# Expert SwiGLU: overflow products in pairs of blocks, with a semaphore of their own for the raw weight buffers

### What does this kernel compute?

```python
def _moe(h, w_router, w_gu, w_down):
    logits = jnp.einsum('bld,de->ble', h, w_router, preferred_element_type=jnp.float32)
    top_v, top_i = lax.top_k(logits, TOP_K)
    gates = jax.nn.softmax(top_v, axis=-1)
    comb = jnp.sum(jax.nn.one_hot(top_i, N_EXPERTS, dtype=jnp.float32) * gates[..., None], axis=-2)
    comb = comb.astype(h.dtype)
    out = jnp.zeros_like(h)
    for e in range(N_EXPERTS):
        out = out + comb[..., e:e + 1] * _swiglu(h, w_gu[e], w_down[e])
    return out
...
def _swiglu(h, w_gu, w_down):
    g, u = jnp.split(h @ w_gu, 2, axis=-1)
    return (jax.nn.silu(g) * u) @ w_down
```

### Which lines change?

With `more`, two blocks' full products are issued back to back, and then the overflow products of both. `pe_used` is now given right after a block's full products and frees only the converted buffers. A new semaphore, `raw_used`, frees the raw buffer: after the overflow products of a block, or, in an expert without them, after the first matmul of the block that reads `wlo`. ScalarE and VectorE wait for `raw_used` ahead of reading overflow results. In every expert, VectorE's product of the overflow slice, and with it the signal `e_gu` that TensorE's transposes wait for, moves from before the next conversion to behind it. The semaphore `zeroed` is merged into `pad_z`.

```diff
--- before.py
+++ after.py
@@ -416,8 +416,8 @@
         ft_hi = sem("ft_hi")
         ft_lo = sem("ft_lo")
         m_ld = [sem(f"m_ld{i}") for i in range(RM)]
-        zeroed = sem("zeroed")
         zero_out = sem("zero_out")
+        raw_used = sem("raw_used")
         disp = sem("disp")
         xr_in = sem("xr_in")
         xro_in = sem("xro_in")
@@ -668,12 +668,12 @@
                 for s, g, j0, nb, o, n in FF_PH:
                     rows = BLK // n
                     for i in range(nb):
-                        sp.wait_ge(pe_used, e * EB + (B_MOE + HL + j0 + i + 1 - RM))
+                        sp.wait_ge(raw_used, e * EB + (j0 + i + 1))
                         sp.dma_start(moe_raw(j0 + i).rearrange("p (k n) -> p k n", n=n),
                                      gu[:, i * rows:(i + 1) * rows, g * FF + o:g * FF + o + n])\
                             .then_inc(m_ld[(j0 + i) % RM], 16)
                 for j in range(DB):
-                    sp.wait_ge(pe_used, e * EB + (B_MOE + HL + GB + j + 1 - RM))
+                    sp.wait_ge(raw_used, e * EB + (GB + j + 1))
                     sp.dma_start(moe_raw(GB + j), down[j * P:(j + 1) * P, :]).then_inc(m_ld[(GB + j) % RM], 16)
 
 
@@ -727,8 +727,8 @@
                                    up[DH * u:DH * (u + 1), d, :, :]).then_inc(stored, 16)
 
             pool.wait_ge(nsq, 2 * T)
-            nc.gpsimd.memset(h[:, 0, :], 0.0).then_inc(zeroed, 1)
-            pool.wait_ge(zeroed, 1)
+            nc.gpsimd.memset(h[:, 0, :], 0.0).then_inc(pad_z, 1)
+            pool.wait_ge(pad_z, 3)
             for e in range(E):
                 pool.dma_start(rows_in[e * PITCH:e * PITCH + P, :], h[:, 0, :]).then_inc(zero_out, 16)
                 pool.dma_start(rows_in[e * PITCH + P:e * PITCH + CAP, :], h[0:OV, 0, :]).then_inc(zero_out, 16)
@@ -1223,37 +1223,43 @@
                 def low_part(b):
                     pe.wait_ge(lo_done, e * EB + (B_MOE + b + 1 + RAW))
 
-                for s, g, j0, nb, o, n in FF_PH:
+                def up_block(s, g, j0, i, n):
                     rows = BLK // n
-                    for i in range(nb):
-                        b = j0 + i
-                        begin(b)
-                        for kk in range(rows):
-                            k = i * rows + kk
-                            if k == 0 and s:
-                                pe.wait_ge(e_gu if g else e_sg, e * NS + s)
-                            w_hi = moe_cols(whi, b, n)[:, kk, :]
-                            nc.tensor.matmul(ps[:, g, 0:n], eT_hi[:, k, :], w_hi, start=(k == 0), stop=False)
-                            nc.tensor.matmul(ps[:, g, 0:n], eT_lo[:, k, :], w_hi, start=False, stop=False)
-                        low_part(b)
-                        for kk in range(rows):
-                            k = i * rows + kk
-                            mm = nc.tensor.matmul(ps[:, g, 0:n], eT_hi[:, k, :], moe_cols(wlo, b, n)[:, kk, :],
-                                                  start=False, stop=(k == KD - 1))
-                        if more:
-                            if b == 0:
-                                pe.wait_ge(go_ev, e + 1)
-                                pe.wait_ge(yo_ev, e + 1)
-                            if g and s and not i:
-                                pe.wait_ge(e_fhi, e * NS + s)
-                            for kk in range(rows):
-                                k = i * rows + kk
-                                for q in range(GROUPS[n]):
-                                    c = kk * n + q * P
-                                    mm = nc.tensor.matmul(ps[q * OV:(q + 1) * OV, 2 + g, 0:P], oT[:, k, :],
-                                                          moe_raw(b)[:, c:c + P], start=(k == 0), stop=(k == KD - 1))
-                        mm.then_inc(pe_used, 1)
-                for j in range(DB):
+                    b = j0 + i
+                    begin(b)
+                    for kk in range(rows):
+                        k = i * rows + kk
+                        if k == 0 and s:
+                            pe.wait_ge(e_gu if g else e_sg, e * NS + s)
+                        w_hi = moe_cols(whi, b, n)[:, kk, :]
+                        nc.tensor.matmul(ps[:, g, 0:n], eT_hi[:, k, :], w_hi, start=(k == 0), stop=False)
+                        nc.tensor.matmul(ps[:, g, 0:n], eT_lo[:, k, :], w_hi, start=False, stop=False)
+                    low_part(b)
+                    for kk in range(rows):
+                        k = i * rows + kk
+                        mm = nc.tensor.matmul(ps[:, g, 0:n], eT_hi[:, k, :], moe_cols(wlo, b, n)[:, kk, :],
+                                              start=False, stop=(k == KD - 1))
+                        if kk == 0 and not more:
+                            mm.then_inc(raw_used, 1)
+                    mm.then_inc(pe_used, 1)
+
+                def up_over(s, g, j0, i, n):
+                    rows = BLK // n
+                    b = j0 + i
+                    if b == 0:
+                        pe.wait_ge(go_ev, e + 1)
+                        pe.wait_ge(yo_ev, e + 1)
+                    if g and s and not i:
+                        pe.wait_ge(e_fhi, e * NS + s)
+                    for kk in range(rows):
+                        k = i * rows + kk
+                        for q in range(GROUPS[n]):
+                            c = kk * n + q * P
+                            mm = nc.tensor.matmul(ps[q * OV:(q + 1) * OV, 2 + g, 0:P], oT[:, k, :],
+                                                  moe_raw(b)[:, c:c + P], start=(k == 0), stop=(k == KD - 1))
+                    mm.then_inc(raw_used, 1)
+
+                def down_block(j):
                     b = GB + j
                     begin(b)
                     if j == 0:
@@ -1271,12 +1277,30 @@
                     for half in range(2):
                         mm = nc.tensor.matmul(ps[:, 4 + half, :], eF_hi[:, j, :], w_lo[:, half, :], start=False,
                                               stop=(j == DB - 1))
+                        if half == 0 and not more:
+                            mm.then_inc(raw_used, 1)
+                    mm.then_inc(pe_used, 1)
+
+                def down_over(j):
+                    for q in range(4):
+                        mm = nc.tensor.matmul(ps[q * OV:(q + 1) * OV, 2, 0:2 * P], oF[:, j, :],
+                                              moe_raw(GB + j)[:, q * 2 * P:(q + 1) * 2 * P], start=(j == 0),
+                                              stop=(j == DB - 1))
+                    mm.then_inc(raw_used, 1)
+
+                for s, g, j0, nb, o, n in FF_PH:
+                    for i0 in range(0, nb, 2):
+                        for i in (i0, i0 + 1):
+                            up_block(s, g, j0, i, n)
+                        if more:
+                            for i in (i0, i0 + 1):
+                                up_over(s, g, j0, i, n)
+                for j0 in range(0, DB, 2):
+                    for j in (j0, j0 + 1):
+                        down_block(j)
                     if more:
-                        for q in range(4):
-                            mm = nc.tensor.matmul(ps[q * OV:(q + 1) * OV, 2, 0:2 * P], oF[:, j, :],
-                                                  moe_raw(b)[:, q * 2 * P:(q + 1) * 2 * P], start=(j == 0),
-                                                  stop=(j == DB - 1))
-                    mm.then_inc(pe_used, 1)
+                        for j in (j0, j0 + 1):
+                            down_over(j)
 
             def extra(e, p):
 
@@ -1643,6 +1667,7 @@
             def take_over(e):
 
                 act.wait_ge(pe_used, B_MOE + HL + e * EB)
+                act.wait_ge(raw_used, RM + e * EB)
                 if e > 1:
                     act.wait_ge(yo_out, 64 * (e - 1))
                 nc.scalar.activation(yo[:, :], ps[:, 2, 0:2 * P], ACT.Copy).then_inc(yo_ev, 1)
@@ -1687,6 +1712,7 @@
                         s, n = G_END[b], WIDTH[G_END[b]]
                         act.wait_ge(pe_used, B_MOE + e * EB + b + 1 + HL)
                         nc.scalar.activation(eg[:, 0:n], ps[:, 0, 0:n], ACT.Silu)
+                        act.wait_ge(raw_used, RM + e * EB + b)
                         nc.scalar.activation(og[:, :], ps[:, 2, 0:P], ACT.Silu).then_inc(e_sg, 1)
                     if b == Y_LAST and e:
                         take_y(e)
@@ -2173,8 +2199,10 @@
                         dve.wait_ge(pe_used, B_MOE + e * EB + b + HL)
                         dve.wait_ge(e_sg, e * NS + s + 1)
                         nc.vector.tensor_tensor(eg[:, 0:n], eg[:, 0:n], ps[:, 1, 0:n], ALU.mult)
+                    conv(e * EB + b + HL)
+                    if b in U_END:
+                        dve.wait_ge(raw_used, RM + e * EB + b)
                         nc.vector.tensor_tensor(og[:, :], og[:, :], ps[:, 3, 0:P], ALU.mult).then_inc(e_gu, 1)
-                    conv(e * EB + b + HL)
                     if b in EXPERT_TURN:
```

(1 more changed line is left out.)

### What did one profiled run look like?

One profiled execution on the slowest core, in us unless ns is written; L12 is line 12 of the kernel. 1 busy time (PEld: TensorE's weight loads), 2 busy tenths in 40 slices (PEclk: granted clock), 3 DMA queues, 4 the chain that ended last, 5 costly groups with the idle time before them and its releaser, 6 DMA issues.

```text
span 1787.6 us, 26716 instructions
## 1 busy us (share of the span) xinstructions
PE 1654.3 (93%) x10020; PEld 1273.0 (71%) x10021; DVE 1101.1 (62%) x1373; ACT 980.1 (55%) x1395; POOL 145.2 (8%) x222
## 2 busy tenths in 40 slices
PE   4999898999999798998799999999999999999990
PEld 2678467888888686567666566678888888888870
DVE  2344665343432633863466566579998989899983
ACT  3343444333322433653455455578888888888871
POOL 3000003000000600600200000000000000000002
PEclk8999999999999899999999999999999999999995
DMA  9764546844333543933387787799999999999973
GB/s 323 242 218 139 188 132 216 295 124 130 118 120 116 141 131 114 295 135 141 131 276 229 242 247 241 236 311 381 381 387 375 388 373 386 384 377 372 384 265 122
DMA packets 190687, 438.12 MB, mean 245 GB/s; under 512 B 15472, under 2 KB 34992, under 8 KB 190560
## 3 DMA queue, kind: packets, MB, share of 16 engines
q1 hardware_dynamic: 176640, 394.31, 64.0%
q0 software_dynamic: 13920, 42.03, 7.1%
HBM read 411.19 MB, written 25.11 MB: 244 GB/s over the span
## 4 chain that ended last, share of the span: by engine, by line
PE 88%; DVE 5%; DMA 3%; ACT 2%; issue 1%; POOL 1%; DVEq 0%; ACTq 0%; POOLq 0%
PE ps L534 10%; PE ps L1236 10%; PE ps L536 10%; PE ps L535 10%; PE ps L1237 9%; PE ps L1241 9%; PE ps L1268 5%; PE ps L1269 5%; PE ps L1272 5%; PE ps L1253 3%; PE ps L833 2%; PE ps L1276 1%; PE ps L871 1%; PE ps L1207 1%; DMA rawb<-in_ev_w_in 1%
## 5 line engine op out<-in xcount | busy, mean ns | idle before, releaser
L507 DVE TENSOR_TENSOR wlo<-rawb,whi 128x1024 fp32r<-128x1024 f32 x288 | 346.2, 1224 | 97.8 <-ACT whi L503 96.6
L503 ACT ACTIVATE whi<-rawb 128x1024 fp32r<-128x1024 f32 x288 | 303.4, 1061 | 117.4 <-PE ps L1253 44.8
L484 DVE TENSOR_TENSOR wlo<-rawb,whi 128x1024 fp32r<-128x1024 f32 x128 | 158.1, 1236 | 307.0 <-ACT whi L479 306.3
L507 DVE TENSOR_TENSOR wlo<-rawx,whi 128x1024 fp32r<-128x1024 f32 x240 | 288.5, 1223 | 74.1 <-ACT whi L503 73.0
L479 ACT ACTIVATE whi<-rawb 128x1024 fp32r<-128x1024 f32 x128 | 135.6, 1060 | 322.4 <-PE ps L536 266.2
L503 ACT ACTIVATE whi<-rawx 128x1024 fp32r<-128x1024 f32 x240 | 252.8, 1061 | 95.6 <-PE ps L1253 34.4
L1236 PE MATMUL ps<-whi,eT_hi 128*128 128x512 f32 (+1 forms) x768 | 293.8, 388 | 3.4 <-DVE eT_lo L2316 1.8
L1237 PE MATMUL ps<-whi,eT_lo 128*128 128x512 f32 (+1 forms) x768 | 282.3, 373 | 0.0
L534 PE MATMUL ps<-whi,hT_hi 128*128 128x512 f32 (+1 forms) x672 | 260.3, 387 | 10.6 <-DVE hT_lo L1867 10.4
L535 PE MATMUL ps<-wlo,hT_hi 128*128 128x512 f32 (+1 forms) x672 | 255.4, 380 | 0.0
L536 PE MATMUL ps<-whi,hT_lo 128*128 128x512 f32 (+1 forms) x672 | 255.4, 380 | 0.0
(11 more groups left out here) (297 smaller groups left out, 1855.1 us busy)
## 6 DMA issues: line engine op xcount, KB each, us to landing
rawb<-in_od_moe_w_gu SPq DMA_DIRECT2D x192, 512.0 KB, 7.4
rawx<-in_od_moe_w_gu SPq DMA_DIRECT2D x160, 512.0 KB, 7.5
rawb<-in_mod_w SPq DMA_DIRECT2D x96, 512.0 KB, 6.5
rawb<-in_od_moe_w_down SPq DMA_DIRECT2D x96, 512.0 KB, 5.7
rawx<-in_od_moe_w_down SPq DMA_DIRECT2D x80, 512.0 KB, 5.5
rawb<-in_ev_ffn_w_gu SPq DMA_DIRECT2D x44, 512.0 KB, 3.7
rawb<-in_od_w_qkv SPq DMA_DIRECT2D x24, 512.0 KB, 3.6
rawb<-in_ev_w_in SPq DMA_DIRECT2D x22, 512.0 KB, 4.8
```

The costliest lines, as they stand in the source:

```text
L484: nc.vector.tensor_tensor(wlo[:, r, :], rawb[:, s, :], whi[:, r, :].bitcast(F32), ALU.subtract).then_inc(lo_done, 1)
L503: nc.scalar.activation(whi[:, moe_slot(i), :], moe_raw(j), ACT.Copy).then_inc(hi_done, 1)
L507: nc.vector.tensor_tensor(wlo[:, moe_slot(i), :], moe_raw(i % EB), whi[:, moe_slot(i), :].bitcast(F32), ALU.subtract).then_inc(lo_done, 1)
```

### What were the times without the change?

| | before |
|---|---|
| median of 3 runs (lowest to highest) | 1793.78 us (1789.72 to 1796.93) |
| profiled execution, time and span | 1789.38 us, 1787.6 us |
| TensorE busy over the span | 1654.3 us (93%) |
| VectorE, ScalarE busy | 1101.1 us (62%), 980.1 us (55%) |
| chain that ended last, TensorE's share | 88% |
| overflow matmul records of gate and up (L1253) | 1408, first at 876.2 us, last at 1124.9 us |
| overflow matmul records of down (L1276) | 352, first at 975.8 us, last at 1173.6 us |
| one conversion of a block, ScalarE L503, VectorE L507 | 1.06 us, 1.22 us |
| VectorE's product of a 512-column slice, L2175, and of its overflow, L2176 | 0.64 us, 0.28 us |

### What was predicted before the run?

The prediction took TensorE to bound both kinds of expert. It summed 24.4 us from fewer width changes less 2.5 us of stalls to about 22 us, forecasting 1772 us, range 1765 to 1784.

### Did it help?

Run time went down by 0.83%.

The changed kernel takes 1779.11 us (median of 6 runs, 1774.9 to 1783.16) beside 1795.32 us before (6 runs, 1789.72 to 1801.77): ratio 0.9917, 95% interval 0.9896 to 0.9937. The span of the profiled execution falls from 1787.6 to 1774.8 us.

The account below looks back on a forecast made before the run.

Parts of the forecast that it names:

- fewer changes of matmul width: Experts 0 and 1, TensorE: pairing halves the changes between 128-wide and 32-wide products, 66 fewer at 0.37 us, 24.4 us gained.
- VectorE's later overflow product: Light experts: the product behind a conversion stalls the last full slice's transposes some 0.4 us each, about 2.5 us in all.
- The buffers: Within experts: converted buffers come free earlier, conversions get about a microsecond more, and loads have about 1.97 us a block.
- The forecast's own two terms: Whole kernel: 24.4 us gained from fewer width changes, less 2.5 us of stalls in light experts, about 22 us.

### Why was the prediction right in direction, and 7 us too low?

The kernel was forecast at 1772 us, 22 us faster, and came to 1779.11 us beside 1795.32, which is 16.2 us faster by the medians (11 to 19 us by the 95% interval) and 12.8 us by the spans of the two profiled executions. The profiled one of the kernel before was a fast one, 1789.38 us. Of the 7 us, 1.5 is that the kernel before came to 1795.32 us and not to the 1793.78 us that the forecast started from; the rest is gain that did not come. Within the trace the balance closes.

**Main cause of the gain: fewer changes of matmul width.** The forecast said that of the 0.80 us an overflow group adds to a block, about 0.37 us is the change between 128-wide and 32-wide products, and that pairing saves 66 of them in experts 0 and 1: 24.4 us. Right, at 0.35 us each. Expert 0 shrank by 9.83 us although its end has 1.37 us more idle time and 0.37 us more for slower transposes of `xro` (0.98 us to the next matmul in place of 0.61): 11.57 us for 33 changes. Expert 1 shrank by 7.37 us despite 1.54 us more idle time and 2.61 us of lower clock in its first pair (6.56 us in place of 3.95): 11.52 us. Together 23.1 us. Three kernels show that it is the count of changes. With the buffers freed early but the overflow products behind every single block the kernel took 1798.34 us, ratio 1.0012, and nothing was left of the gain. In pairs an overflow group without a change takes 0.47 us. With the overflow products in groups of four, 15 changes fewer in expert 0 than with pairs gave 5.13 us more from its blocks, 0.34 us each. The two kinds of product differ in more than width: the full ones have rounded operands, the overflow ones plain float32 in four groups of 32 columns. Which of these the 0.35 us belongs to, no run separates. The Trainium skill, TensorEngine Tiling (Array Packing), section Key Properties, says that changing the tiling mode drains TensorE; the trace agrees as far as it shows, with the weight loader standing still for 0.36 us ahead of and 0.20 us behind each such group. A drain itself has no row.

**VectorE's later overflow product: right.** The forecast put a stall of about 0.4 us into each light expert, 2.5 us in all, since the transposes of the last full slice come two blocks behind its end. A light expert took 94.87 us in place of 94.35 from expert 3 on, 0.52 us, 3.1 us over six; with the product back ahead of the conversion it took 94.35 us again.

**The buffers: right.** The forecast said that neither the converted nor the raw buffers would hold TensorE up within an expert. In the changed kernel TensorE has no wait for a conversion in any expert.

**The step that was missing: the ends of experts 0 and 1.** The forecast counted blocks and took the passage from one expert to the next as unchanged. There TensorE's instruction queue makes a jump of 3.74 to 4.11 us, in both kernels, and the matmuls issued ahead of it hide part of it: the next matmul starts 0.37 us (behind expert 0) or 0.46 to 0.51 us (behind expert 1) after the jump's end in all six kernels. Before, the tail was one block's 8 short overflow records behind long full ones, and the jump began 2.77 us ahead of the last matmul's end; now it is 16 short records, and the jump begins 1.05 us ahead. The idle time grew from 1.71 to 3.08 us and from 1.61 to 3.15 us, 2.9 us together. Behind these gaps the granted clock was at 1.2 GHz, which cost another 4.4 us (0.37 and 2.61 us as above, and 1.38 us in expert 2, whose first two blocks took 4.19 us in place of 2.81). With the last pair's overflow products put ahead of its full ones, the jump began 3.50 us ahead of the end, the idle times fell to 2.15 and 1.98 us, and the expert part took 3.5 us less. That was less than the 9 us that I expected of it, since the jump itself then took 5.27 us, and the clock fell all the same.

Sum: 23.1 less 3.1, less 2.9, less 4.4 is 12.7 us; the expert part shrank by 866.47 - 853.81 = 12.7 us. The forecast's own two terms leave 20.0 us, close to its 22; the 7.3 us at two jumps are what it lacked.

The Trainium skill, Runtime: NRT & Kernel Launch, section Instruction fetch mechanics, says that instructions are prefetched in sequence and that a taken branch to a place outside what is loaded stalls until that has been fetched by DMA. The trace agrees: each jump out of experts 0 and 1 holds one instruction packet of 16 KB and ends 1.35 to 1.47 us behind that packet, while the test at the head of a light expert, which only leads on, lasts 0.07 to 0.08 us. Not every jump stalls: the test ahead of expert 1, which leads to instructions kept apart too, took 0.25 us. The jump took 5.27 us with the overflow products first and 6.40 to 7.35 us in groups of four because its packet started late, 2.9 us and 4.0 to 5.0 us behind the jump's start, against 1.2 to 1.8 us before and after the change. Both kernels had heavier loads in the 3 us ahead of the jump (309 to 343 GB/s, against 209 to 227). That the loads hold the packet up is argued; no run varied the loads alone.

### What carries over to other kernels?

Price a small matmul of another tile width by two terms, its own work (here 0.47 us) and the change there and back (here 0.35 us), and batch small ones between the large ones until buffers forbid it. Then look at the end of the body: what stands ahead of a taken jump should be the instructions that run longest, since a tail of short ones hides less of it, and the gap may cost a second time through the clock. Look for the jump's instruction packet among the loads too: here the jump was longest where most loads were in flight. A signal that the next stage waits for goes ahead of work that has slack, even where the product looks unimportant.

### What did the runs show of the hardware?

- Going from full 128-wide products to the 32-wide float32 ones and back costs 0.34 to 0.35 us, in three counts of 33, 33 and 15 changes.
- A jump into or out of an expert that holds one 16 KB instruction packet of TensorE's lasts 3.4 to 7.4 us in these kernels and ends 1.3 to 1.5 us behind the packet. Out of experts 0 and 1 it begins 1.05 us ahead of the end of the matmuls with 16 short overflow records at the tail, 2.77 us with 8 of them behind full ones, 3.50 to 3.79 us with full matmuls.
- The granted clock fell to 1.2 GHz around some short idle stretches: behind 1.61, 1.71 and 1.93 us of idle time it stayed at 2.4 GHz, behind 3.08 and 3.15 us the next full matmuls started 0.42 us apart in place of 0.23. With 1.98 and 2.15 us of idle time behind two full blocks it fell too, about a microsecond after the matmuls had begun again.
- A conversion buffer given back one overflow group earlier was worth nothing, ratio 1.0012, where TensorE set the pace.
